# Query convolutions moved behind the inverse recursion in a hybrid DeltaNet and latent-attention step on eight cores

## The edit

The eight query chunks are copied raw from PSUM into SBUF by ScalarE, with two of them in PSUM banks that the key products used; VectorE convolves them later ("qc", between the joins of the inverse), and ScalarE applies silu in place. Their squares move from GpSimd to ScalarE. The recursion's 8 parts follow chunks Q0 to Q7, all behind the last value chunk. The inner corners are loaded after Q8 and no longer after Q17. The chain of the key products (sums of squares, decay, product, store) comes one C chunk later, and the load of the diagonal blocks follows the last C chunk. The attention-query chunks come before the merge gates. Unit 18 is held until "g3" is done, and the outer corners' load is issued behind it; before, unit 17 was held until the transposes were done, with the corners' load ahead of it.

```diff
-OUTER_UNIT = 17
+HELD_UNIT = 18
...
     for h in range(H):
-        extra.setdefault(5 + h, []).append(("df", h))
-        extra.setdefault(6 + h, []).insert(0, ("kk", h))
-    extra[14] = [("xl", 0), ("inv", 0)]
+        extra.setdefault(6 + h, []).append(("df", h))
+        extra.setdefault(7 + h, []).insert(0, ("kk", h))
...
-    extra = {9: [("inv", 1)], 10: [("inv", 2)], 11: [("qs", 0)], 12: [("inv", 3)], 13: [("qk", 0)], 14: [("qk", 1), ("inv", 4)],
-             15: [("inv", 5), ("inv", 6), ("inv", 7)], 16: [("qe", 0)], 17: [("nb", 0)]}
...
+    extra = {n: [("inv", n)] for n in range(NINV)}
+    extra[NINV] = [("nb", 0)]
+
+    late = [[("xt", 0), ("xt", 1)], [("xt", 2), ("xt", 3)], [("g1", 0), ("g1", 1)], [("qc", 0)], [], [("g2", 0), ("g2", 1), ("qc", 1), ("qc", 2)], [], [("g3", 0), ("qc", 3)], [("g3", 1), ("qc", 4), ("qc", 5)], [],
+            [("f1", 0), ("f1", 1), ("qc", 6), ("s0", 0)], [], [("f2", 0), ("f2", 1), ("qc", 7)], [],
+            [("f3", 0), ("f1", 2)], [("f3", 1), ("f1", 3), ("qs", 0)], [("f2", 2), ("f2", 3)], [("f3", 2), ("qk", 0), ("qk", 1), ("kx", 0), ("vx", 0)], [("f3", 3), ("qe", 0)]]
...
+    def query_bank(n):
+
+        return 4 + 2 * (TURN[("kk", H - 2)] % 2) + n - 2 if n in (2, 3) else n % 4
...
-        for h in range(5, H):
-            sp_key_products(sp, h)
+        sp_key_products(sp, 4)
+        sp_key_products(sp, 5)
         for i, (name, width, parts) in enumerate(Q_UNITS):
-            if i == OUTER_UNIT:
-                sp.wait_ge(s_sd, made(("xt", 3)))
+            if i in (1, 2):
+                sp_key_products(sp, 5 + i)
+            if i == HELD_UNIT:
+                sp.wait_ge(s_sd, made(("g3", 1)))
+            if i == HELD_UNIT + 1:
                 sp.dma_start(N12[0:CHUNK], scr["outer"]).then_inc(s_n12, 16)
...
-        if n < 4:
-            pe.wait_ge(s_conv, 2 * H - 1 + n // 2)
-            if n == 0:
-                pe.wait_ge(s_hq, KD)
-        elif n - 4 < Q_ZA:
-            pe.wait_ge(s_qcv, n - 3)
-        else:
-            pe.wait_ge(s_qev, n - 3 - Q_ZA)
+        if n == 0:
+            pe.wait_ge(s_conv, 2 * H - 1)
+            pe.wait_ge(s_hq, KD)
+        if n == 2:
+            pe.wait_ge(*read_until(("kk", H - 2)))
+        if n == 6:
+            pe.wait_ge(s_conv, 2 * H)
+        if n >= 4:
+            pe.wait_ge(s_qev, n - 3)
...
         if n < Q_ZA:
-            return
-        act.wait_ge(s_qc, n + 1)
-        src = PS[:, n % 4, 0:TQ]
-        if n < Q_ZB:
+            x = act.activation(raw_q[:, n], PS[:, query_bank(n), 0:HQ], ACT.Copy)
+        elif n < Q_ZB:
             x = act.activation(za[:, n - Q_ZA], src, ACT.Silu)
...
+        if kind == "qc":
+            act.wait_ge(s_qcv, t + 1)
+            x = act.activation(qd[:, t], qd[:, t], ACT.Silu)
+            x.then_inc(s_qsl, 1)
+        if kind == "qs":
+            act.drain()
+            act.activation(wide(qsq), wide(qd), ACT.Square).then_inc(s_qsq, 1)
...
-    def dve_Q(dve, n):
-        if n >= Q_ZA:
-            return
-        if n == 0:
-            dve.wait_ge(s_silu, 2 * H)
-        x = PS[:, n % 4, 0:HQ]
+    def dve_query_conv(dve, n):
+
+        x = raw_q[:, n]
         lo = STATE_LO - (T - HQ)
-        dve.wait_ge(s_qc, n + 1)
+        dve.wait_ge(s_qev, n + 1)
         dve.tensor_tensor(x[:, lo:lo + 3], x[:, lo:lo + 3], stc[:, n], ALU.add)
         dve.tensor_copy(edge[:, n], x[:, HQ - 3:HQ])
-        if n >= 2:
-            dve.wait_ge(s_qsl, n - 1)
-        dve.drain()
-        dve_taps(dve, cvq[:, n % 2], x, 4, n, TQ).then_inc(s_qcv, 1)
+        dve.drain()
+        dve_taps(dve, qd[:, n], x, 4, n, TQ).then_inc(s_qcv, 1)
```

More of the change, by code:

```diff
@@ L86 @@
     + [("w_in", 256, [(0, COL_ZB + 256 * i)]) for i in range(4)] \
-    + [("w_in", 256, [(0, COL_G + 256 * i)]) for i in range(8)] \
     + [("w_in", P, [(P * j, COL_Q + QH * (2 * i + j)) for j in range(2)]) for i in range(4)] \
     + [("w_in", ROPE, [(ROPE * j, COL_Q + QH * (4 * i + j) + HD) for j in range(4)]) for i in range(2)] \
+    + [("w_in", 256, [(0, COL_G + 256 * i)]) for i in range(8)] \
     + [("w_ada", 256, [(0, 2 * D + 256 * i)]) for i in range(4)]
@@ L92 @@
 NQC = 2 * (NQU - 4)
-Q_ZA, Q_ZB, Q_G, Q_QN, Q_QR = 8, 16, 24, 40, 48
+Q_ZA, Q_ZB, Q_QN, Q_QR, Q_G = 8, 16, 24, 32, 36
 NG = 4
 NINV = 8
-OUTER_UNIT = 17
+HELD_UNIT = 18
 SUB = 32
@@ L116, in make_order @@
             order.append(("lt", t - 2))
-    extra = {0: [("lt", 6), ("dec", 0)], 1: [("lt", 7), ("gc", 0)], 2: [("gt", 0)], 4: [("ss", 0)], 5: [("sx", 0)]}
-    extra[8] = [("ss", 1)]
-    extra[9] = [("sx", 1)]
+    extra = {0: [("lt", 6), ("dec", 0)], 1: [("lt", 7), ("gc", 0)], 2: [("gt", 0)], 5: [("ss", 0)], 6: [("sx", 0)]}
+    extra[9] = [("ss", 1)]
+    extra[10] = [("sx", 1)]
     for h in range(H):
-        extra.setdefault(5 + h, []).append(("df", h))
-        extra.setdefault(6 + h, []).insert(0, ("kk", h))
-    extra[14] = [("xl", 0), ("inv", 0)]
+        extra.setdefault(6 + h, []).append(("df", h))
+        extra.setdefault(7 + h, []).insert(0, ("kk", h))
     for u in range(2 * H):
@@ L127, in make_order @@
     order.append(("Cend", 0))
-    extra = {9: [("inv", 1)], 10: [("inv", 2)], 11: [("qs", 0)], 12: [("inv", 3)], 13: [("qk", 0)], 14: [("qk", 1), ("inv", 4)],
-             15: [("inv", 5), ("inv", 6), ("inv", 7)], 16: [("qe", 0)], 17: [("nb", 0)]}
-    late = [[("xt", 0), ("xt", 1)], [("xt", 2), ("xt", 3)], [("g1", 0), ("g1", 1)], [], [("g2", 0)], [("g2", 1), ("s0", 0)], [], [("g3", 0)], [("g3", 1)], [], [("f1", 0), ("f1", 1)], [], [("f2", 0), ("f2", 1)], [],
-            [("f3", 0), ("f1", 2)], [("f3", 1), ("f1", 3)], [("f2", 2), ("f2", 3)], [("f3", 2), ("kx", 0), ("vx", 0)], [("f3", 3)]]
+    extra = {n: [("inv", n)] for n in range(NINV)}
[3 more added lines that the diff above has]
+            [("f3", 0), ("f1", 2)], [("f3", 1), ("f1", 3), ("qs", 0)], [("f2", 2), ("f2", 3)], [("f3", 2), ("qk", 0), ("qk", 1), ("kx", 0), ("vx", 0)], [("f3", 3), ("qe", 0)]]
     for t in range(NT - 1):
@@ L338, in build @@
     gcT = at(DD + 7168, P)
-    cvq = at(DD, 2, TQ)
-    qsq = at(DD + 320, H, TQ)
+    raw_q = at(QALL - H * HQ, H, HQ)
+    qsq = at(QS + 4 * H * TQ, H, TQ)
     Xt_twice = at(DD + 3072, 4 * SUB, SUB)
@@ L346, in build @@
     Nb = at(DD, NT, H, SUB)
-    B1, Pb = ([at(x, NT // 2, H, SUB) for x in (DD + 7168, DD + 2048)] for _ in range(2))
+    B1, Pb = ([at(x, NT // 2, H, SUB) for x in (W0 + 6144, DD + 2048)] for _ in range(2))
     A1, Pm = ([at(DD + 1024 + 1024 * slot, 2, H, CHUNK) for slot in range(2)] for _ in range(2))
@@ L501, in side, with read_until @@
         return PS[:, q:q + 2].rearrange("p b n -> p (b n)")
+    def query_bank(n):
+        return 4 + 2 * (TURN[("kk", H - 2)] % 2) + n - 2 if n in (2, 3) else n % 4
+    def read_until(job):
+        return s_sr[TURN[job] % 2], 2 * (TURN[job] // 2 + 1)
     def quarters(x):
@@ L591, in sp_program @@
                 sp.wait_ge(s_wlo, u - N_RAW + 1)
-            if u >= H + 3:
-                sp_key_products(sp, u - H - 3)
+            if u >= H + 4:
+                sp_key_products(sp, u - H - 4)
             sp.dma_start(raw[u], w_in[:, :, D + P * u:D + P * u + P]).then_inc(s_raw[u % N_RAW], 16)
-        for h in range(5, H):
-            sp_key_products(sp, h)
+        sp_key_products(sp, 4)
+        sp_key_products(sp, 5)
         for i, (name, width, parts) in enumerate(Q_UNITS):
-            if i == OUTER_UNIT:
-                sp.wait_ge(s_sd, made(("xt", 3)))
+            if i in (1, 2):
[3 more added lines that the diff above has]
+            if i == HELD_UNIT + 1:
                 sp.dma_start(N12[0:CHUNK], scr["outer"]).then_inc(s_n12, 16)
@@ L806, in pe_Q @@
                 c = k % 4
-                x = pe.matmul(PS[32 * c:32 * c + 32, n % 4, 0:256], crep[:, k], w[:, k], start=(k < 4), stop=(k >= 4), skip_group_check=True)
+                x = pe.matmul(PS[32 * c:32 * c + 32, query_bank(n), 0:256], crep[:, k], w[:, k], start=(k < 4), stop=(k >= 4), skip_group_check=True)
         else:
@@ L810, in pe_Q @@
             for k in range(KD):
-                x = pe.matmul(PS[:, n % 4, 0:HQ - lo], w[:, k, P * half:P * half + P], Hq[:, k, lo:HQ], start=(k == 0), stop=(k == KD - 1))
+                x = pe.matmul(PS[:, query_bank(n), 0:HQ - lo], w[:, k, P * half:P * half + P], Hq[:, k, lo:HQ], start=(k == 0), stop=(k == KD - 1))
         x.then_inc(s_qc, 1)
@@ L945, in pe_U @@
     def pe_U(pe):
-        pe.wait_ge(s_qev, NQC + NG - Q_ZA)
+        pe.wait_ge(s_qev, NQC + NG)
         for t in range(NT):
@@ L1218, in act_Q @@
     def act_Q(act, n):
-        if 1 <= n <= Q_ZA:
-            act.wait_ge(s_qcv, n)
-            act.activation(qd[:, n - 1], cvq[:, (n - 1) % 2], ACT.Silu).then_inc(s_qsl, 1)
+        act.wait_ge(s_qc, n + 1)
+        src = PS[:, query_bank(n), 0:TQ]
+        if n == Q_G + H - 1:
+            act.wait_ge(s_qcv, Q_ZA)
+        if n == Q_G + H:
+            act.wait_ge(s_sd, made(("qs", 0)))
         if n < Q_ZA:
-            return
```

(28 more changed lines are left out.)

## What the kernel has to compute

```python
def _short_conv(u, buf, w_conv):
    full = jnp.concatenate([buf, u], axis=1)
    out = full[:, 0:T] * w_conv[0]
    for i in range(1, CONV_W):                      # 4 taps
        out = out + full[:, i:i + T] * w_conv[i]
    return jax.nn.silu(out), full[:, -(CONV_W - 1):]

# per head and chunk of 64 tokens
L = jnp.where(tri_strict, einsum(kb, kc) * decay, 0.0)
tinv = triangular_solve(eye + L, eye, lower=True)
w = tinv @ (kb * eg[..., None]);  u = tinv @ (vc * bc[..., None])
attn = einsum(qc, kc) * decay
def step(S, xs):
    vnew = u_ - w_ @ S
    o = qg_ @ S + attn_ @ vnew
    S = S * gl_[..., None, None] + jnp.swapaxes(kd_, -1, -2) @ vnew
```

## The kernel as it stood

| | |
|---|---|
| time, median of 3 runs | 779.9 us (778.81 to 792.83) |
| the profiled execution's own time | 781.22 us, span 779.4 us |
| spans of the 8 cores | 765.5 to 779.4 us |
| busy: PE, DVE, ACT, POOL | 91%, 58%, 36%, 11% |
| TensorE busy in 320 to 345 us, granted clock | 16.58 of 25 us, 0.80 |
| TensorE busy in 370 to 400 us, granted clock | 25.46 of 30 us, 0.89 |
| TensorE busy in 450 to 545 us, granted clock | 93.98 of 95 us, 1.00 |
| DMA share of its 16 engines, 373 to 386 us | 1.00, 280 GB/s |

### One profiled run, no edit

How to read it: one execution, slowest core, us unless ns; L and a number is a source line. 1 busy time by engine, 2 the same in 40 slices (tenths; PEclk the granted TensorE clock), 3 DMA queues, 4 the chain that set the end, 5 groups by cost and what they waited for, 6 DMA issues and landing times.

```text
span 779.4 us, 13725 instructions; the slowest of 8 cores (765.5 to 779.4 us)
## 1 busy us (share of the span) xinstructions
PE 713.0 (91%) x5311; PEld 603.0 (77%) x5311; DVE 455.6 (58%) x1107; ACT 277.4 (36%) x461; POOL 88.5 (11%) x102
## 2 busy tenths in 40 slices
PE   3488899999999999599798999999999999999998
PEld 0157898877878888599797999998777777366987
DVE  0654776756997997587851114665787733556222
ACT  4157334632452532011232233444544424333100
POOL 0155112000110100021100000000211121000000
PEclk9999999999999999799898999999999999999999
DMA  8992223241254443766976553117441120400285
GB/s 251 283 276 76 86 65 114 74 115 27 59 112 99 79 91 64 230 173 190 258 171 184 157 116 56 55 55 234 131 175 40 48 89 8 136 1 1 74 274 167
DMA packets 113184, 95.37 MB, mean 122 GB/s; under 512 B 29456, under 2 KB 105616, under 8 KB 112864
## 3 DMA queue, kind: packets, MB, share of 16 engines
q1 hardware_dynamic: 110384, 84.84, 39.6%
q0 software_dynamic: 2736, 9.67, 4.3%
HBM read 87.52 MB, written 6.97 MB: 121 GB/s over the span
## 4 chain that ended last, share of the span: by engine, by line
PE 65%; DVE 16%; DMA 5%; issue 4%; ACT 3%; SPq 3%; DVEq 2%; ACTq 0%
PE PS L788 14%; PE PS L811 12%; PE PS L990 7%; PE PS L1128 4%; PE PS L775 4%; DVE region L1537 3%; PE PS L931 2%; PE PS L927 2%; PE PS L1091 2%; DMA region<-in_w_ada 2%; PE PS L1063 2%; DMA region<-in_w_in 2%; SPq L662 2%; PE PS L925 1%; DVE region L1731 1%
## 5 line engine op out<-in xcount | busy, mean ns | idle before, releaser
L788 PE MATMUL PS<-region,region 128*128 128x512 f32 x768 | 177.9, 391 | 0.8 <-DVE region L1528 0.8
L788 PEld LDWEIGHTS PS<-region,region 128*128 128x128 f32 x768 | 143.1, 188 | 32.3 <-issue 1.7
L811 PE MATMUL PS<-Hq,region 128*128 128x133 f32 (+1 forms) x832 | 109.1, 293 | 13.0 <-DVE region L1537 8.4
L811 PEld LDWEIGHTS PS<-Hq,region 128*128 128x128 f32 x832 | 105.3, 203 | 14.3 <-issue 8.6
L990 PE MATMUL PS<-region,region 128*128 128x512 f32 x384 | 92.4, 395 | 3.6 <-DVE region L1784 2.0
L990 PEld LDWEIGHTS PS<-region,region 128*128 128x128 f32 x384 | 70.7, 188 | 21.6 <-issue 5.3
L1537 DVE SCALAR_TENSOR_TENSOR region<-PS,tab,region 128x133 f32<-128x133 f32 (+3 forms) x72 | 70.1, 973 | 5.4
L1128 PE MATMUL PS<-region,region 128*128 128x133 f32 x384 | 45.5, 277 | 2.7 <-DMA region<-in_w_o_mla 1.6
L2000 POOL TENSOR_TENSOR region<-region,region 128x512 fp32r<-128x512 f32 x16 | 22.9, 1434 | 213.4 <-ACT region L1398 213.4
L1128 PEld LDWEIGHTS PS<-region,region 128*128 128x128 f32 x384 | 44.3, 189 | 3.5 <-DMA region<-in_w_o_mla 2.1
L775 PE MATMUL PS<-region,region 128*128 128x296 f32 x240 | 35.3, 308 | 1.5 <-ACTq L1188 1.5
(11 more groups left out here) (306 smaller groups left out, 1115.7 us busy)
## 6 DMA issues: line engine op xcount, KB each, us to landing
region<-in_w_in SPq DMA_DIRECT2D x20, 1024.0 KB, 8.3
region<-in_w_in SPq DMA_DIRECT2D x24, 512.0 KB, 5.2
region<-in_w_ada SPq DMA_DIRECT2D x16, 512.0 KB, 10.2
region<-in_x SPq DMA_DIRECT2D x8, 512.0 KB, 11.2
region<-scratch_gcum POOLq DMA_DIRECT2D x8, 512.0 KB, 5.7
region<-in_w_ada SPq DMA_DIRECT2D x4, 1024.0 KB, 6.0
region<-scratch_latT SPq DMA_DIRECT2D x16, 256.0 KB, 2.7
region<-in_w_o_dn SPq DMA_DIRECT2D x4, 1024.0 KB, 7.7
```

The lines of the kernel that those rows point to most:

```text
L788: last = pe.matmul(PS[:, 2 * (u % 2) + b], w[u % 2][:, k], x[:, k, 512 * b:512 * b + 512], start=(k == 0 and first), stop=(k == KD - 1 and ...
L811: x = pe.matmul(PS[:, n % 4, 0:HQ - lo], w[:, k, P * half:P * half + P], Hq[:, k, lo:HQ], start=(k == 0), stop=(k == KD - 1))
```

## Measured

New time over old: 1.0117, so slower.

The change makes the kernel slower: over eight executions of each on the same chips the median is 790.83 us against 781.21 us. The ratio is 1.0117, with a 95% interval of 1.0087 to 1.0147, which is some 9 us. The profiled execution took 788.32 us, its span on the slowest core (core 4) 786.5 us. In some executions of any of these kernels the cores of one die or of both ran at a lower granted clock: the ratios and the times of the experiments leave them out, and where a figure is said to be of cores 0 to 3 or 4 to 7 it comes from a die that kept its clock (the kernel before with the hold put in has no execution in which both did).

A forecast was written before the change was run, and what follows sets the result against it. It took the stretch as bound by TensorE, losing to idle time and the slow clock after it. Sum: 779.9 - 9.8 + 2 + 3 - 2 = 773, then 772 us for old weight wait moving off; range 763 to 779.

The forecast's parts named there:

- The wait of 8.4 us for VectorE goes: After query chunks 0 and 1: the 8.42 us wait and 1.4 us of slow chunks behind it go, about 9.8 us.
- The recursion does not become the new end: Ahead of the transposes: diagonals come near 330 us instead of 319, but transposes only follow chunk 26 at about 370 us.
- The weight stream's wait grows by some 2 us: Chunks 0 to 25, now without side products between them: TensorE's wait for weights, 4.5 us before, grows by some 2 us.
- The hope that part of the old wait would move away with the inner corners' load: Some of the old weight wait was the inner corners' load, which moves off it: 772 us instead of 773.
- The held unit costs 3 us: At chunk 36: unit 18 lands late after only one chunk (2 us) of cover, 3 us more.
- The hold halves the issue gap of 3.7 us: TensorE's 3.7 us on issue should halve, since unit 18 and the outer corners are held back: 2 us less.
- this way to the other side: Weight stream starves TensorE from the start and at the held unit, slow clock each time, costing over 9.8 us: 784 us.

The follow-up runs named there:

- the variant with early queries: Changed kernel, hold and raw copies kept, with query convolutions right behind the last value chunk and query norms and scores after chunks 12 to 15: 785.55 us, ratio 1.0112.

## Looking back

### Why the prediction was wrong

The forecast was 772 us, 8 us faster; the kernel became 1.17% slower (a ratio of 1.0117; medians 790.83 and 781.21 us). The main cause is the hold on weight unit 18, which makes about half of the loss. Its load is issued only when the last "g3" product has ended, lands 7.24 us later, and one chunk of 2 us covers it. TensorE waited 3.9 to 7.1 us there, depending on the core, and ran at the lower clock afterwards. The forecast had charged 3 us for this. With nothing but the hold taken out of the variant with early queries, the ratio to the kernel before fell from 1.0112 (1.0083 to 1.0142) to 1.0050 (1.0027 to 1.0072), about 5 of the 9 us. Put alone into the kernel before, the hold made the slowest of cores 4 to 7 4.3 us slower (777.9 against 773.6 us). Taken out of the changed kernel, it left the slowest of these cores 5.2 us behind the kernel before (778.8 against 773.6 us): the other half is not the hold's. By stages of the median core, 6.0 us were gained up to the transposes and 0.7 us up to the end of the joins' third product, and 13.6 us were lost between there and the recurrence, where the forecast had 3 (the 8.5 us of norms and scores that only moved are taken out of both).

Point by point:

- **The wait of 8.4 us for VectorE goes: right.** Four query chunks run on without a break after the last value chunk, and the stretch from the first query chunk to the first transposes fell from 72.9 to 58.4 us in the median core. 8.5 us of that are the norms and scores, which only moved away, so 6.0 us were gained there, where the sum had 9.8 less 2 or more for the weight stream.
- **The recursion does not become the new end: right.** On the profiled core TensorE did not wait for VectorE ahead of the transposes, which came at 376.75 us where about 370 was forecast.
- **The weight stream's wait grows by some 2 us: right in kind, near in size.** Before the transposes TensorE waited 12.5 - 5.3 = 7.2 us for weights on the profiled core, against 4.5 us before. The hope that part of the old wait would move away with the inner corners' load was not borne out: that load (issued at 329.27 us) and the diagonals' (issued at 318.43 us) now stand beside the weights, and the DMA share was 0.98 from 320 to 340 us.
- **The held unit costs 3 us: the term that was mis-sized most.** A unit that takes 8.3 us to land and is covered by one chunk of 2 us leaves a wait of some 6 us by the forecast's own figures; it charged 3, and nothing for the clock behind the wait, although it had just charged that to another one. On the profiled core the wait was 5.32 us; then a chunk took 3.92 us instead of 2.08, the first transposes 3.62 instead of 2.0 and two chunks 6.52 instead of 3.9: another 6.1 us, 11.4 us in all. On six of the eight cores the slow clock cost only 1.6 to 2.3 us, so that wait and clock made 5.5 to 9.4 us there. From the end of the joins' third product to the recurrence, the variants with early queries, with and without the hold, differ by 8.9 us (44.2 and 35.3 us), and the hold alone in the kernel before lengthened the stretch by 10.1 us. The granted clock of the profiled core was 0.76 between 412 and 440 us, part of the time at 1.2 GHz; the Trainium skill, "TensorE: Matmul & The Clock Gate", Part 1, says of this gate that it follows how busy the array has recently been. By that rule the clock falls after a wait, and the trace agrees.
- **The hold halves the issue gap of 3.7 us: right, and more than that, but the pay is small.** The gap was 0.9 us. Without the hold it was 4.9 us in this layout and 5.3 us with the queries early, and the hold buys 2.2 to 5.6 us between the transposes and the end of "g3". In the kernel before it bought 4.6 us. That is less than the 5.8 to 10.1 us that it costs right behind, in each pair of kernels. Why the gap grew from 3.7 to 5 us in the new order was not tried alone. What differs is what the queue carries: in 16 us around the gap 7491 packets for 2.94 MB with the queries early and no hold, against 2786 for 3.82 MB before, since two attention-query units, loaded in quarters of 256 KB, now stand there.
- **The norms and scores, moved behind the joins, had no term at all.** Norms and scores cost 13.0 us there (57.2 us against 44.2 with them early), 8.5 us before: TensorE waited 2.7 us for the squares, and the one-column products were followed by a slow clock, as before but this time with the scores slow as well, in 5.44 us instead of 3.5. Squaring the queries earlier, with the hold undone, took the 2.7 us wait away and no time (778.8 to 787.1 us against 780.4 to 784.0 us). Moving them back did not help either, for the stretch ahead of the transposes then rose by 13.9 us, with a wait of 2.9 us for the recursion. The place of the queries makes no difference to the time (1.0112 against 1.0117).
- **The load without cover lands at a different time on every core.** The four cores whose wait for unit 18 was 5.3 us or more have spans of 780.4 to 786.5 us, the four with 3.9 to 4.1 us are at 775.4 to 776.2 us. The loss is not one core's, though: the mean span rose by 7.2 us and the longest by 7.1.

The forecast had named this way to the other side: starvation at the start and again at the held unit, with the slow clock after each, ending at 784 us. Both came, the second far larger than the first; the mechanism was seen, and given too little weight and still too small a size.

What is left when both the hold and the late queries are undone is still half a per cent slower than before (1.0050), with the 8.4 us wait gone. That wait was turned into others: 7.4 us for weights, 2.5 us for the recursion and 1.6 us for the squares on one core, so that the stretch up to the transposes is as long as before (72.9 us), and the joins take 36.2 us instead of 32.1 with the larger issue gap. Which part of the change (order of units, later key products, earlier corners) makes these was not separated.

### What to carry to other kernels

A load that is held back to keep the queue clear must still be issued as long before its use as it takes to land, and its cover is counted in work that stands between the two; here 2 us stood against 7.2. A wait of TensorE costs more than its length, since the next groups run at the lower clock. How much more cannot be told from the length: it was 1.4 us behind a wait of 8.4 us, 2.8 behind 3.5, 2.3 behind 7.1 and 6.1 behind 5.3, so a forecast needs a range. Small transfers that compete with the weights (here the corners' load) can be held back without holding the weights, but what stands behind them in the same queue is then held too. When a stall is removed in a stretch that also loads weights nearly as fast as it uses them, the stall had been letting the loads get ahead: expect part of it, or all, to return as waits for weights.

### What the runs showed of the hardware

- TensorE can show no idle time and still lose half its speed. With the squares ready early, eight pairs of one-column products (434 to 438 us) were followed on core 6 by 30 us without a gap at a mean granted clock of 0.59 (440 to 470 us), the first chunk of them in 3.89 us instead of 2.08. On core 4 of the same execution (mean clock 0.89) only one chunk (3.76 us) and the scores (5.26 us) were slow.
- A stretch of small products (the two groups "g2", x128 in 2.2 us each) can run out of instructions: an "issue" gap of 3.7 us before, 4.9 to 5.3 us in the new order, none with the hold alone in the kernel before. The trace shows what ends it. In the changed kernel with the hold undone, core 4, TensorE stands from 388.94 to 393.88 us; the queue of instruction loads moves one packet of 16 KB in that time (the line below), from 390.97 to 392.55 us, and the products go on 1.3 us after it. All 89 issue gaps of TensorE between 376 and 450 us, over the eight cores of all eight kernels, end 1.3 to 1.6 us after such a packet. In this gap the DMA share is 0.87, and the packets are nearly all under 512 bytes (2037 of 2045).

```profile
q8 instruction: 1, 0.02, 2.0%
```

- The DMA row of the held unit shows 0.37 us on the queue, while the chain shows 7.24 us to its landing. The Trainium skill, "Perfetto Trace Analysis", section "Per-instruction lifecycle: what the profiler-reported window actually captures", says that for DMAs the movement of the data falls outside the reported window; the trace agrees.
